# Stick-breaking attention: one block of 128 keys per step against pairs of keys with one logarithm and one decay per pair

## The chip, the cores and the metric

The kernel runs on the 8 cores of one Trainium2 chip. Every core runs the same program on its own data, with no traffic between cores. The metric is the device time in microseconds (us) of the slowest core.

## The reference

One decoder layer over 4 sequences of 8192 tokens plus 16 meta tokens, width 1024, 8 heads of 128. A combined projection gives q, k, v, an attention gate, and the input and the gate of a linear recurrence (RG-LRU). The attention is stick-breaking and strictly causal:

```python
z = einsum('bhqd,bhkd->bhqk', qi, kh) * scale
log_beta = log_sigmoid(z)
log_1m = where(mask, log_beta - z, 0.0)
suffix = cumsum(log_1m, axis=3, reverse=True) - log_1m
w = where(mask, exp(log_beta + suffix), 0.0)
out = einsum('bhqk,bhkd->bhqd', w, vh)
```

With e = exp(z) and L = ln(1 + e), log_1m is -L, and the weight of a key is e times exp of minus the sum of L over this key and all later allowed keys. The attention output and the recurrence output are each RMS-normalised and gated, then one output projection, an RMS norm and the residual follow.

## The kernel before

Each core has one sequence and every other block of 128 queries: 32 query blocks of its own (NQ), against up to 65 blocks of 128 keys (NBK). Four stages follow each other, with a join of all engines between them:

1. Projection (`proj_*`, from line 250): 17 tiles of up to 4 token blocks; x is loaded, normalised, transposed and multiplied. K, V, Q and the gate go to DRAM (`KTs`, `Vs`, `Qs`, `Gs`). V is stored by one DMA per tile (line 268), in runs of up to 1 KB.
2. Recurrence (`lru_*`), result to DRAM (`Ls`).
3. Attention (lines 1016 to 1280).
4. Output projection (`out_*`, from line 1316): for each of the 32 query blocks, SP loads the block of `Ls` (`lb`) and the residual; PE multiplies the attention block, held in SBUF as `attg`, into `YA` and `lb` into `YL`; DVE, ACT and POOL finish the norm and the residual.

In the attention, eight groups G of four query blocks (512 columns of queries) per head make 64 groups. A group walks its key blocks `kb` from the latest to the first; one step handles one block of 128 keys (on the partitions) by up to 512 queries. A step whose keys lie on the diagonal has fewer columns (`col0`) or a mask (`diag`). The list `its` has 2368 steps in the order written out by hand: groups follow each other, and the last six steps of one are interleaved with the first six of the next. One step, by function:

- `scores` (PE, line 1116): Z = K Q, one matmul into PSUM (five Z buffers).
- `expz` (ACT, line 1175): E = exp(Z), fp32 in SBUF.
- `mask_e` (DVE, line 1221, only diagonal steps).
- `softplus` (ACT, line 1190; 1187 for the two earliest key blocks): Lb = ln(1 + E), bf16.
- `suffix` (PE, lines 1127 and 1134): two more matmuls add to Z minus the sum of Lb within the block (triangle) and minus the sum over the later blocks, from the running sum SL.
- `carry` (DVE, line 1237): SL_next = SL + Lb, bf16. POOL zeroes SL at the start of each group (lines 1104, 1105).
- `weights` (ACT, line 1199): Wt = exp(Z), bf16. `mask_w` (DVE, line 1245) masks it on diagonal steps.
- `values` (PE, line 1148): O += V Wt.

At a group's end ACT squares O (line 1204), PE sums the squares over partitions (line 1155), DVE adds them to `ssacc` (line 1258) and writes the gated O to `attg` (line 1262). Each engine works through its own list in order; ACT's is:

```python
for i in range(n + 1):
    if i + 1 < n:
        expz(i + 1)
    if i < n:
        softplus(i)
    if i >= 1:
        weights(i - 1)
```

SP loads K, Q, V and the gate of a whole head into one of two buffer sets (lines 1088 to 1096).

Of the kernel before, what the change touches and what calls it, by code (L numbers as in the profile page):

```python
# [12 lines left out]
D = 1024  # L13
NCH = 8
H = 8
N_META = 16
EPS = 1e-6
NV = 88
QSCALE = float(1.0 / np.sqrt(128.0))


def build(SEQ):
# [28 lines left out]
    Vs = nc.dram_tensor("Vs", [H, 128, NBK, 128], BF16).ap()  # L51
# [17 lines left out]
    ssacc = nc.alloc_sbuf_tensor("ssacc_s", [128, NQ], F32)  # L69
# [92 lines left out]
    with ExitStack() as es:  # L162
# [71 lines left out]
        def proj_sp():  # L234
# [20 lines left out]
            for ti in range(NT):  # L255
# [5 lines left out]
                if ti == 0:  # L261
                    for gi in range(4, 8):
# [5 lines left out]
                sp.dma_start(out=Vs.rearrange("h p k d -> p h k d")[:, :, b0:b0 + nb, :],  # L268
                             in_=vst[sl][:, :, :nb, :]).then_inc(s_vst[sl], 16)
# [187 lines left out]
        def proj_dve():  # L457
# [22 lines left out]
            for ti in range(NT):  # L480
# [8 lines left out]
                for bi in range(nb):  # L489
                    for half in range(2):  # L490
                        dve.wait_ge(s_pv1, v + 1)
                        if bi == 0 and half == 0 and ti >= 2:
                            dve.wait_ge(s_vst[sl], 16 * (ti // 2))
# [520 lines left out]

    with ExitStack() as es_outer:
        attg = es_outer.enter_context(nc.sbuf_tensor("attg", [128, H, MYT], BF16))
        s_attg = sem("attg")
        s_ssa = sem("ssacc")

        with ExitStack() as es:  # L1020
            KT = [es.enter_context(nc.sbuf_tensor(f"KT{i}", [128, TOK], BF16)) for i in range(2)]
            Vh = [es.enter_context(nc.sbuf_tensor(f"Vh{i}", [128, NBK, 128], BF16)) for i in range(2)]
            Qh = [es.enter_context(nc.sbuf_tensor(f"Qh{i}", [128, MYT], BF16)) for i in range(2)]
            Gh = [es.enter_context(nc.sbuf_tensor(f"Gh{i}", [128, MYT], BF16)) for i in range(2)]
            NZ = 5
            E = [es.enter_context(nc.sbuf_tensor(f"E{i}", [128, 512], F32)) for i in range(2)]
            Lb = [es.enter_context(nc.sbuf_tensor(f"Lb{i}", [128, 512], BF16)) for i in range(3)]
            Wt = [es.enter_context(nc.sbuf_tensor(f"Wt{i}", [128, 512], BF16)) for i in range(3)]
            SL = [es.enter_context(nc.sbuf_tensor(f"SL{i}", [128, 512], BF16)) for i in range(4)]
            sqb = [es.enter_context(nc.sbuf_tensor(f"sqb{i}", [128, 512], BF16)) for i in range(2)]  # L1030
            Z = [es.enter_context(nc.psum_tensor(f"Z{i}", [128, 512], F32)) for i in range(NZ)]
            O = [es.enter_context(nc.psum_tensor(f"O{i}", [128, 512], F32)) for i in range(2)]
            SSB = es.enter_context(nc.psum_tensor("SSB", [128, 512], F32))
# [3 lines left out]
            s_qh = [sem(f"qh{i}") for i in range(2)]  # L1037
            s_gh = [sem(f"gh{i}") for i in range(2)]
            s_z = sem("z")
            s_e = sem("e")  # L1040
            s_em = sem("em")
            s_l = sem("l")
            s_c = sem("c")
            s_sl0 = sem("sl0")
            s_sl = sem("sl")
            s_w = sem("w")
            s_wm = sem("wm")
            s_pv = sem("pv")
            s_sqb = sem("sqb")
            s_ssb = sem("ssb")  # L1050


            glist = []
            for h in range(H):
                for G in range(NG):
                    j0 = 4 * G
                    kb_max = 2 * (j0 + 3) + 2
                    grp = []
                    for kb in range(kb_max, -1, -1):
                        jj_min = max(j0, (kb - 1) // 2) if kb >= 2 else j0  # L1060
                        grp.append(dict(h=h, G=G, j0=j0, kb=kb, col0=(jj_min - j0) * 128,
                                        diag=kb % 2 == 0 and kb >= 2 and (kb - 2) // 2 >= j0,
                                        first=kb == kb_max, last=kb == 0, gi=h * NG + G, sli=kb_max - kb))
                    glist.append(grp)
            its = []
            for g, A in enumerate(glist):
                head_len = 6 if g > 0 else 0
                T = min(6, len(A) - 6) if g + 1 < len(glist) else 0
                its += A[head_len:len(A) - T]
                for q in range(6 if T else 0):  # L1070
                    if q < T:
                        its.append(A[len(A) - T + q])
                    its.append(glist[g + 1][q])
            n = len(its)

            ndiag = [0]
            ncar = [0]
            prev = []
            seen = {}
            for i, it in enumerate(its):  # L1080
                ndiag.append(ndiag[-1] + (1 if it["diag"] else 0))
                ncar.append(ncar[-1] + (0 if it["last"] else 1))
                prev.append(seen[it["gi"]] if it["gi"] in seen else -1)
                seen[it["gi"]] = i
            end = seen
            mine = [[i for i in range(n) if its[i]["gi"] == g] for g in range(H * NG)]

            def att_sp():
                for h in range(H):
                    s = h % 2  # L1090
                    if h >= 2:
                        sp.wait_ge(s_attg, NG * (h - 1))
                    sp.dma_start(out=KT[s][:], in_=KTs[h, :, :]).then_inc(s_kT[s], 16)
                    sp.dma_start(out=Qh[s][:], in_=Qs[h, :, :]).then_inc(s_qh[s], 16)
                    sp.dma_start(out=Vh[s][:], in_=Vs[h, :, :, :]).then_inc(s_vh[s], 16)
                    sp.dma_start(out=Gh[s][:], in_=Gs[h, :, :]).then_inc(s_gh[s], 16)

            def att_pool():
                for g in range(H * NG):
                    base = (g % 2) * 2  # L1100
                    if g >= 2:
                        pool.wait_ge(s_c, end[g - 2] + 1)
                        pool.wait_ge(s_sl, ncar[end[g - 2] + 1])
                    pool.memset(SL[base][:, :], 0.0).then_inc(s_sl0, 1)  # L1104
                    pool.memset(SL[base + 1][:, :], 0.0).then_inc(s_sl0, 1)

            def att_pe():
                def scores(i):
                    it = its[i]
                    c0, hs, q0 = it["col0"], it["h"] % 2, it["j0"] * 128  # L1110
                    if it["first"] and it["G"] == 0:
                        pe.wait_ge(s_kT[hs], 16 * (it["h"] // 2 + 1))
                        pe.wait_ge(s_qh[hs], 16 * (it["h"] // 2 + 1))
                    if i >= NZ:
                        pe.wait_ge(s_w, i - NZ + 1)
                    pe.matmul(Z[i % NZ][:, c0:512], lhsT=KT[hs][:, it["kb"] * 128:(it["kb"] + 1) * 128],  # L1116
                              rhs=Qh[hs][:, q0 + c0:q0 + 512], start=True, stop=False,
                              skip_group_check=True).then_inc(s_z, 1)

                def suffix(i):  # L1120
                    it = its[i]
                    c0 = it["col0"]
                    cur = (it["gi"] % 2) * 2 + it["sli"] % 2
                    oc0 = c0 + 128 if it["diag"] else c0
                    pe.wait_ge(s_l, i + 1)
                    pe.wait_ge(s_e, i + 1)
                    m = pe.matmul(Z[i % NZ][:, c0:512], lhsT=trineg, rhs=Lb[i % 3][:, c0:512], start=False,  # L1127
                                  stop=not oc0 < 512, skip_group_check=True)
                    if oc0 < 512:
                        if it["first"]:  # L1130
                            pe.wait_ge(s_sl0, 2 * (it["gi"] + 1))
                        else:
                            pe.wait_ge(s_sl, ncar[prev[i] + 1])
                        m = pe.matmul(Z[i % NZ][:, oc0:512], lhsT=onesneg, rhs=SL[cur][:, oc0:512], start=False,  # L1134
                                      stop=True, skip_group_check=True)
                    m.then_inc(s_c, 1)
# [368 lines left out]
```

## Time and profile before

| | us |
|---|---|
| median of 2 runs | 6155.33 (6146.79 to 6163.87) |
| the profiled execution, its own time | 6046.78 |
| its span on the slowest core (core 7) | 6045.7 |
| spans of the 8 cores | 6016.8 to 6045.7 |
| busy time: PE 4107.8, ACT 4690.0, DVE 2254.9, POOL 352.9 | |

The profile is one execution of the program, shown for its slowest core. PE is TensorE, PEld its weight loads, DVE VectorE, ACT ScalarE, POOL GpSimd, SP the queue that issues the DMAs. In a timeline row the first number is the start and the second the length, both in us; in square brackets stands how long the engine was idle before it and what ended that. Two rows of one engine can overlap: the distance of their starts is what one costs in a full queue. In a row of groups the numbers behind the bar are busy us and the mean ns of one. PEclk is the granted TensorE clock as a share of 2.4 GHz.

### The profile page before, as it was taken

To read this page: it belongs to the slowest core of one execution; us is meant where nothing else is said; L and a number is where in the kernel's file an instruction comes from. 1 tells how busy PE (TensorE), PEld (TensorE's weight loads), DVE (VectorE), ACT (ScalarE), POOL (GpSimd) and SP (SyncE) were. 2 spreads that over 40 slices of the span, in tenths; PEclk is the share of its full clock that TensorE was granted. 3 is DMA by queue.
4 is the path that set the end of the run, shared out by engine and by line. 5 is a ranking of instruction groups with operands and counts; after the bars stand their busy time and mean duration, and the time that the engine had idled before them with its cause. 6 is when DMAs were issued, how large, how long until landed. Compare 5 with 4: busy or idle time off the path is not lost.

```text
span 6045.7 us, 99984 instructions; the slowest of 8 cores (6016.8 to 6045.7 us)
## 1 busy us (share of the span) xinstructions
PE 4107.8 (68%) x19280; PEld 1821.1 (30%) x19280; DVE 2254.9 (37%) x4921; ACT 4690.0 (78%) x9693; POOL 352.9 (6%) x589
## 2 busy tenths in 40 slices
PE   6888883555555546676667776677676677676587
PEld 3454552222222222222222222222222222222233
DVE  2222224666666653333333333333233333333244
ACT  4444445666666659999999999999999999999711
POOL 0000000000000000000000000000000000000133
PEclk9999996777777779999999999999999999999888
DMA  6322323111111020010010010010010010000244
GB/s 194 97 103 99 104 79 101 37 37 38 38 37 38 28 90 1 1 43 1 1 43 1 1 43 1 1 43 1 1 43 1 1 43 1 1 1 1 67 139 129
DMA packets 172414, 262.12 MB, mean 43 GB/s; under 512 B 47040, under 2 KB 126272, under 8 KB 167616
## 3 DMA queue, kind: packets, MB, share of 16 engines
q1 hardware_dynamic: 171840, 255.73, 12.5%
q8 instruction: 206, 3.38, 0.2%
q14 instruction: 368, 3.01, 0.2%
HBM read 179.68 MB, written 76.02 MB: 42 GB/s over the span
## 4 chain that ended last, share of the span: by engine, by line
ACT 40%; PE 28%; issue 20%; DMA 4%; DVE 4%; ACTq 2%; POOL 1%; DVEq 0%; SPq 0%; POOLq 0%
ACT Lb L1190 20%; ACT E L1175 6%; PE Z L1127 4%; PE PV L353 3%; PE O L1148 3%; PE PC L765 2%; PE PK L339 2%; PE Z L1134 2%; PE PK L377 2%; ACT Wt L1199 2%; PE Z L1116 2%; PE PX L758 2%; DVE SL L1237 2%; DMA xtA<-xs 1%; ACT At L877 1%
## 5 line engine op out<-in xcount | busy, mean ns | idle before, releaser
L1237 DVE TENSOR_TENSOR SL<-SL,Lb 128x512 bf16<-128x512 bf16 (+3 forms) x2304 | 928.8, 403 | 2078.9 <-ACT Lb L1190 2039.8
L1175 ACT ACTIVATE E<-Z 128x512 f32<-128x512 f32 (+3 forms) x2368 | 1631.5, 689 | 24.1 <-PE Z L1116 19.1
L1190 ACT ACTIVATE Lb<-E 128x512 bf16<-128x512 f32 (+3 forms) x2240 | 1631.3, 728 | 6.7 <-DVE SL L1237 4.0
L1199 ACT ACTIVATE Wt<-Z 128x512 bf16<-128x512 f32 (+3 forms) x2368 | 1624.5, 686 | 5.9 <-PE O L1148 3.9
L1127 PE MATMUL Z<-Lb,cbf_s 128*128 128x512 bf16 (+3 forms) x2368 | 870.0, 367 | 929.8 <-ACT Lb L1190 846.6
L1148 PE MATMUL O<-Wt,Vh 128*128 128x512 bf16 (+3 forms) x2368 | 871.8, 368 | 56.1 <-ACT Wt L1199 14.1
L1116 PE MATMUL Z<-Qh,KT 128*128 128x512 bf16 (+3 forms) x2368 | 876.0, 370 | 17.1 <-DMA Qh<-Qs 17.0
L1134 PE MATMUL Z<-SL,cbf_s 128*128 128x512 bf16 (+3 forms) x2304 | 847.2, 368 | 0.2
L1127 PEld LDWEIGHTS Z<-Lb,cbf_s 128*128 128x128 bf16 x2368 | 227.3, 96 | 1826.4 <-issue 1813.7
L1148 PEld LDWEIGHTS O<-Wt,Vh 128*128 128x128 bf16 x2368 | 229.4, 97 | 448.4 <-issue 399.6
L339 PE MATMUL PK<-uTA,Wb1a 128*128 128x512 bf16 (+1 forms) x1088 | 254.1, 390 | 58.0 <-ACT kst L425 50.8
L758 PE MATMUL PX<-uTB,Wb1b 128*128 128x512 bf16 (+1 forms) x1088 | 289.7, 417 | 2.2 <-ACT uTB L841 1.3
L739 PE MATMUL TPB<-cbf_s,ubB 128*128 128x128 bf16 x520 | 65.8, 306 | 311.4 <-ACT ubB L834 311.4
L1116 PEld LDWEIGHTS Z<-Qh,KT 128*128 128x128 bf16 x2368 | 230.1, 97 | 120.4 <-issue 32.5
L377 PE MATMUL PK<-uTA,Wb1a 128*128 128x256 bf16 (+1 forms) x2176 | 243.2, 268 | 30.3 <-DVE gst L509 27.7
L765 PE MATMUL PC<-xlb,Dg 128*128 128x512 bf16 (+1 forms) x544 | 147.8, 398 | 157.7 <-ACT xlb L861 157.7
L1134 PEld LDWEIGHTS Z<-SL,cbf_s 128*128 128x128 bf16 x2304 | 222.5, 97 | 86.1 <-issue 7.9
L1370 ACT ACTIVATE junkO<-yt 128x1024 bf16<-128x1024 f32 x32 | 33.8, 1058 | 267.7 <-DVE yt L1410 267.7
L353 PE MATMUL PV<-Wb1a,uTA 128*128 128x512 bf16 x1040 | 231.1, 380 | 0.0
L1104 POOL MEMSET SL<- 128x512 bf16 x64 | 33.5, 524 | 3240.0 <-PE Z L1134 3202.0
L377 PEld LDWEIGHTS PK<-uTA,Wb1a 128*128 128x128 bf16 x2176 | 200.0, 99 | 74.4 <-issue 50.6
L440 ACT ACTIVATE qst<-PK 128x256 bf16<-128x256 f32 (+1 forms) x136 | 50.4, 372 | 214.6 <-PE PK L377 214.4
(106 smaller groups left out, 4547.4 us busy)
## 6 DMA issues: line engine op xcount, KB each, us to landing
xtA<-xs SPq DMA_DIRECT2D x65, 512.0 KB, 6.8
xtB<-xs SPq DMA_DIRECT2D x65, 512.0 KB, 5.9
KT<-KTs SPq DMA_DIRECT2D x8, 2080.0 KB, 8.3
Vh<-Vs SPq DMA_DIRECT2D x8, 2080.0 KB, 15.5
stgA<-w_in SPq DMA_DIRECT2D x8, 2048.0 KB, 13.0
KTs<-kst SPq DMA_DIRECT2D x16, 1024.0 KB, 4.2
Vs<-vst SPq DMA_DIRECT2D x16, 1024.0 KB, 4.3
xr<-xs SPq DMA_DIRECT2D x32, 512.0 KB, 4.7
```

The lines of the kernel that those rows point to most:

```text
L339: m = pe.matmul(PK[g % 3][:, :TW], lhsT=Wb[:, c, 1024 + h * 128:1024 + (h + 1) * 128], rhs=rhs, start=c == 0, stop=c == NCH - 1, skip_grou ...
L353: m = pe.matmul(PV[v % 3][:, :], lhsT=uT[:, c, bi, :], rhs=Wb[:, c, 2048 + half * 512:2048 + (half + 1) * 512], start=c == 0, stop=c == NC ...
L377: m = pe.matmul(o, lhsT=Wb[:, c, col0 + h * 128:col0 + (h + 1) * 128], rhs=rhs, start=c == 0, stop=c == NCH - 1, skip_group_check=True)
L758: m = pe.matmul(PX[p][:, :TW], lhsT=Wb[:, c, cc * 128:(cc + 1) * 128], rhs=rhs, start=c == 0, stop=c == NCH - 1, skip_group_check=True)
L1116: pe.matmul(Z[i % NZ][:, c0:512], lhsT=KT[hs][:, it["kb"] * 128:(it["kb"] + 1) * 128], rhs=Qh[hs][:, q0 + c0:q0 + 512], start=True, stop=F ...
L1127: m = pe.matmul(Z[i % NZ][:, c0:512], lhsT=trineg, rhs=Lb[i % 3][:, c0:512], start=False, stop=not oc0 < 512, skip_group_check=True)
L1134: m = pe.matmul(Z[i % NZ][:, oc0:512], lhsT=onesneg, rhs=SL[cur][:, oc0:512], start=False, stop=True, skip_group_check=True)
L1148: pe.matmul(O[gi % 2][:, c0:512], lhsT=Vh[hs][:, it["kb"], :], rhs=Wt[i % 3][:, c0:512], start=it["first"], stop=it["last"], skip_group_ch ...
L1175: act.activation(out=E[i % 2][:, c0:512], in_=Z[i % NZ][:, c0:512], func=AF.Exp).then_inc(s_e, 1)
L1190: act.activation(out=Lb[i % 3][:, c0:512], in_=E[i % 2][:, c0:512], func=AF.Ln, bias=1.0).then_inc(s_l, 1)
L1199: act.activation(out=Wt[i % 3][:, c0:512], in_=Z[i % NZ][:, c0:512], func=AF.Exp).then_inc(s_w, 1)
L1237: dve.tensor_tensor(out=SL[nxt][:, c0:512], in0=SL[cur][:, c0:512], in1=Lb[i % 3][:, c0:512], op=ALU.add).then_inc(s_sl, 1)
```

## The change

Attention only is rewritten, with what it needs around it.

- A step now handles a pair of key blocks' worth, 256 keys: partition p has keys 2p and 2p+1 of the 256 (K is read with a step of two for each parity, V is stored token by token so that both parities can be loaded side by side). The first key block stays a single step. There are 1152 pair steps and 64 single ones.
- ACT takes exp of both parities in one instruction of up to 2x512 columns; then one logarithm of X = (1+e0)(1+e1), and one exp R of the running log sum, per pair of keys.
- DVE makes F = min(e0,cap)+1, G = min(e1,cap)·F, W0 = min(e0,cap)·R and W1 = G·R. POOL makes X = G + F.
- The suffix sum stays in one PSUM bank per stream (C): `trineg` adds this step's sums, ACT reads it, then `restneg` adds the rest of the step's total. SL, `carry`, the zeroing and `mask_w` are gone.
- Two query groups, one of each of two streams, alternate step by step, through the whole attention.
- At a group's end the squares are added up by POOL in fp32 (`acc`), and the gated O goes to DRAM (`As`); the output stage loads it block by block (`la`), as `lb`. Q and the gate are loaded by group, not by head.
- V is stored by one DMA per token block, in runs of 256 bytes.

The diff, cut to its core:

```diff
@@ projection, att_sp
-                sp.dma_start(out=Vs.rearrange("h p k d -> p h k d")[:, :, b0:b0 + nb, :],
-                             in_=vst[sl][:, :, :nb, :]).then_inc(s_vst[sl], 16)
+                for bi in range(nb):
+                    sp.dma_start(out=Vs.rearrange("h t d -> t h d")[(b0 + bi) * 128:(b0 + bi + 1) * 128, :, :],
+                                 in_=vst[sl][:, :, bi, :]).then_inc(s_vst[sl], 16)
@@ attention
+            NE, NF, NGB, NXB, NL, NR, NW = 6, 2, 5, 2, 3, 3, 3
+            its = [it for two in zip(*streams) for it in two]
@@ att_pool
+                def product(i):
...
+                    pool.wait_ge(s_g, pi + 1)
+                    if pi >= NXB:
+                        pool.wait_ge(s_l, pair_at[pi - NXB] + 1)
+                    pool.tensor_tensor(out=X[pi % NXB][:, c0:512], in0=Gb[pi % NGB][:, c0:512], in1=F[pi % NF][:, c0:512],
+                                       op=ALU.add).then_inc(s_x, 1)
...
+                for k in range(-3, n + 4):
+                    if 0 <= k + 3 < n:
+                        product(k + 3)
+                    if 0 <= k - 4 < n:
+                        square_sum(k - 4)
@@ att_pe
+                for k in range(-5, n + 2):
+                    if 0 <= k - 1 < n:
+                        rest(k - 1)
+                    if 0 <= k + 5 < n:
+                        scores(k + 5)
+                    if 0 <= k - 2 < n:
+                        values(k - 2)
+                    if 0 <= k + 1 < n:
+                        suffix(k + 1)
@@ att_act
+                        act.activation(out=E[i % NE][:, :, c0:512], in_=Z[i % 2][:, :, c0:512],
+                                       func=AF.Exp).then_inc(s_e, 1)
...
+                        act.activation(out=Lb[i % NL][:, c0:512], in_=X[pi % NXB][:, c0:512],
+                                       func=AF.Ln).then_inc(s_l, 1)
...
+                    act.activation(out=R[i % NR][:, c0:512], in_=C[it["st"]][:, c0:512], func=AF.Exp).then_inc(s_r, 1)
...
+                for k in range(-4, n + 3):
+                    if 0 <= k + 4 < n:
+                        expz(k + 4)
+                    if 0 <= k + 1 < n:
+                        logs(k + 1)
+                    if 0 <= k < n:
+                        decay(k)
+                    if 0 <= k - 3 < n:
+                        square(k - 3)
@@ att_dve
+                    if pi >= NF:
+                        dve.wait_ge(s_x, pi - NF + 1)
+                    dve.tensor_scalar(out=F[pi % NF][:, c0:512], in0=E[i % NE][:, 0, c0:512], scalar1=ECAP, scalar2=1.0,
+                                      op0=ALU.min, op1=ALU.add).then_inc(s_f, 1)
...
+                    dve.scalar_tensor_tensor(out=Gb[pi % NGB][:, c0:512], in0=E[i % NE][:, 1, c0:512], scalar=ECAP,
+                                             in1=F[pi % NF][:, c0:512], op0=ALU.min, op1=ALU.mult).then_inc(s_g, 1)
...
+                        dve.scalar_tensor_tensor(out=Wt[i % NW][:, 0, c0:512], in0=E[i % NE][:, 0, c0:512], scalar=ECAP,
+                                                 in1=R[i % NR][:, c0:512], op0=ALU.min, op1=ALU.mult)
...
+                    dve.tensor_tensor(out=Wt[i % NW][:, 1, c0:512], in0=Gb[pi % NGB][:, c0:512], in1=R[i % NR][:, c0:512],
+                                      op=ALU.mult).then_inc(s_w, 1)
...
+                for k in range(-3, n + 4):
+                    if 0 <= k - 4 < n:
+                        group_end(k - 4)
+                    if 0 <= k + 3 < n:
+                        mask(k + 3)
+                        one_plus(k + 3)
+                    if 0 <= k - 1 < n:
+                        weight0(k - 1)
+                    if 0 <= k + 3 < n:
+                        second(k + 3)
+                    if 0 <= k - 1 < n:
+                        weight1(k - 1)
@@ out_sp, out_pe
+                    sp.dma_start(out=la[s][:, :, :],
+                                 in_=As.rearrange("c p t -> p c t")[:, :, j * 128:(j + 1) * 128]).then_inc(s_la[s], 16)
...
+                        if hh == 0:
+                            pe.wait_ge(s_la[s], 16 * (j // 2 + 1))
-                            m = pe.matmul(YA[s][hh][:, :], lhsT=attg[:, h, j * 128:(j + 1) * 128],
+                            m = pe.matmul(YA[s][hh][:, :], lhsT=la[s][:, h, :],
```

## Rows read from the trace of the kernel before

**Rows 1.** Busy time of each engine in the attention and in the output stage.

```profile
core 7: us, PE busy (x) PEld busy (x) DVE busy (x) ACT busy (x) POOL busy (x), PEclk, DMA share, GB/s
...
2219.00:5698.30 3479.30, 2414.37 (x9664) 917.58 (x9664) 1091.10 (x2944) 3382.93 (x7169) 63.34 (x128) 0.97 0.04 16
5698.30:6045.70 347.40, 258.93 (x1024) 107.20 (x1024) 138.51 (x176) 45.28 (x80) 115.68 (x129) 0.83 0.47 146
```

**Rows 2.** Groups of instructions in the attention, full width.

```profile
L1190 ACT ACTIVATE Lb<-E 128x512 bf16<-128x512 f32 x1856 | 1464.4, 789 | 0.2
L1237 DVE TENSOR_TENSOR SL<-SL,Lb 128x512 bf16<-128x512 bf16 x1920 | 816.6, 425 | 1870.2 <-ACT Lb L1190 1837.3 <-ACT Lb L1187 32.6
L1116 PE MATMUL Z<-Qh,KT 128*128 128x512 bf16 x1984 | 768.5, 387 | 0.0
```

**Rows 3.** Timeline of ACT in the attention.

```profile
5401.06 0.68 ACT L1190 ACTIVATE Lb<-E 128x512 bf16<-128x512 f32 x1
5401.58 0.65 ACT L1199 ACTIVATE Wt<-Z 128x512 bf16<-128x512 f32 x1
5402.06 0.66 ACT L1175 ACTIVATE E<-Z 128x512 f32<-128x512 f32 x1
5402.53 0.70 ACT L1190 ACTIVATE Lb<-E 128x512 bf16<-128x512 f32 x1
```

**Rows 4.** Timeline of ACT in the projection, 1024 columns from PSUM.

```profile
389.08 1.94 ACT L398 ACTIVATE uTA<-TPA 128x1024 bf16<-128x1024 bf16 x2
```

**Rows 5.** Timeline of DVE in the recurrence.

```profile
1027.72 0.42 DVE L955 TENSOR_TENSOR T<-T,tm_s 128x256 f32<-128x256 f32 x1
1028.06 0.69 DVE L958 TENSOR_TENSOR Vt<-At 128x512 f32<-128x512 f32 x1
1028.92 0.69 DVE L962 SCALAR_TENSOR_TENSOR Vt<-Vt,tht 128x512 f32<-128x512 f32 x1 [0.17 <-DVE Vt L958]
1029.53 0.28 DVE L966 SCALAR_TENSOR_TENSOR Gsg<-tgt,PG 128x128 f32<-128x128 f32 x1
```

**Rows 6.** Timeline of DVE in the output stage, one input from SBUF.

```profile
5714.09 5.48 DVE L1396 CAST Wo<-stgO 128x512 bf16<-128x512 f32 x16 [15.82 <-DMA stgO<-w_out]
```

**Rows 7.** Groups of POOL instructions, by shape.

```profile
L1391 POOL TENSOR_TENSOR ot<-ot,xr 128x1024 f32<-128x1024 f32 x32 | 75.2, 2349 | 53.1 <-DVE ot L1416 53.1
L1384 POOL TENSOR_SCALAR ssy<-ssy 128x1 f32<-128x1 f32 x32 | 6.1, 190 | 170.7 <-ACT junkO L1370 170.7
```

**Rows 8.** Timeline of the recurrence; only its DVE and POOL rows stand here.

```profile
1117.76 1.29 DVE L983 TENSOR_TENSOR_SCAN Hs<-At,Hs,Vt 128x512 f32<-128x512 f32 x1 [0.17 <-DVE Vt L978]
1117.79 0.55 POOL L709 TENSOR_TENSOR ssB<-ssB,cst_s 128x1 f32<-128x1 f32 x1
...
1118.97 0.66 DVE L978 TENSOR_TENSOR Vt<-T,Vt 128x512 f32<-128x512 f32 x1
...
1119.19 0.86 POOL L709 TENSOR_TENSOR ssB<-ssB,cst_s 128x1 f32<-128x1 f32 x1
...
1119.81 1.29 DVE L983 TENSOR_TENSOR_SCAN Hs<-At,Hs,Vt 128x512 f32<-128x512 f32 x1 [0.17 <-DVE Vt L978]
...
1120.13 0.95 POOL L706 TENSOR_SCALAR ssB<-ssB 128x1 f32<-128x1 f32 x1
```

**Rows 9.** Timeline of the projection; only a DVE and a POOL row stand here.

```profile
380.84 0.75 DVE L464 TENSOR_SCALAR ubA<-xtA,ssA 128x1024 bf16<-128x1024 f32 x1 [0.92 <-POOL ssA L291]
...
381.16 0.49 POOL L288 TENSOR_SCALAR ssA<-ssA 128x1 f32<-128x1 f32 x1 [0.49 <-ACT junkA L391]
```

**Rows 10.** Waits in the output stage: us in total, times, longest us.

```profile
PE YL L1355 <- DMA lb<-Ls: 53.0, 16, 3.6
```

**Rows 11.** DMA issues of the output stage: count, KB each, median us to landing.

```profile
lb<-Ls SPq DMA_DIRECT2D x30, 256.0 KB, 3.9
```

**Rows 12.** Timeline of SP's queue in the projection.

```profile
456.71 0.38 SPq L268 DMA_DIRECT2D Vs<-vst  x1
...
475.35 3.07 SPq L250 DMA_DIRECT2D xtA<-xs  x4
```

More of the change, by code:

```diff
@@ L521, in build @@
         stores = [(ti + 1) // 2 if i else (ti + 2) // 2 for i in range(2) for ti in [NT - 1]]
+        vstores = [sum(tiles[ti][1] for ti in range(NT) if ti % 2 == i) for i in range(2)]
         qstores = [sum(1 for ti in range(NT) if ti % 2 == i and my_blocks(*tiles[ti])) for i in range(2)]
@@ L1028, in build @@
[L1028 to L1031, printed above, removed]
+            Qg = [[es.enter_context(nc.sbuf_tensor(f"Qg{a}{b}", [128, 512], BF16)) for b in range(2)] for a in range(2)]
@@ L1054, in build @@
+            streams = [[], []]
+            ngroup = [0, 0]
             for h in range(H):
[L1055 to L1064, printed above, removed]
@@ L1085, in build @@
-            end = seen
-            mine = [[i for i in range(n) if its[i]["gi"] == g] for g in range(H * NG)]
+                if not it["last"]:
+                    pair_at.append(i)
+                npair.append(npair[-1] + (not it["last"]))
+                ndiag.append(ndiag[-1] + it["diag"])
+                nrest.append(nrest[-1] + (not it["last"]))
+                nend.append(nend[-1] + it["last"])
+            ends = [i for i in range(n) if its[i]["last"]]
+            end_of = {(its[i]["st"], its[i]["gn"]): e for e, i in enumerate(ends)}
@@ L1098, in att_pool @@
-            def att_pool():
[L1099 to L1105, printed above, removed]
+                    sp.dma_start(out=Vh[s][:, 0, :], in_=Vs[h, 0:128, :]).then_inc(s_vh[s], 16)
@@ new lines, in att_sp @@
+                for gn in range(2):
+                    for st in range(2):
+                        queries(st, gn)
+                    if gn == 0:
+                        heads(0)
+                heads(1)
+                for e, i in enumerate(ends):
+                    it = its[i]
+                    st, gn, q0 = it["st"], it["gn"], it["j0"] * 128
+                    sp.wait_ge(s_attg, e + 1)
+                    sp.dma_start(out=As[it["h"], :, q0:q0 + 512], in_=ast[st][gn % 2][:]).then_inc(s_as[st][gn % 2], 16)
+                    if gn + 2 < ngroup[st]:
+                        queries(st, gn + 2)
+                    if (e + 1) % NG == 0 and it["h"] + 2 < H:
+                        heads(it["h"] + 2)
@@ L1109, in scores @@
                     it = its[i]
[L1110 to L1118, printed above, removed]
+                    c0, hs, st, gn, sb = it["col0"], it["h"] % 2, it["st"], it["gn"], it["sb"]
@@ L1129, in suffix @@
[L1129 to L1136, printed above, removed]
+                    if i >= 2:
+                        pe.wait_ge(s_r, i - 1)
@@ new lines, in suffix, with rest @@
+                    pe.matmul(C[st][:, c0:512], lhsT=trineg, rhs=Lb[i % NL][:, c0:512], start=it["first"], stop=it["last"],
+                              skip_group_check=True).then_inc(s_tri, 1)
+                def rest(i):
+                    it = its[i]
+                    c0, st = it["col0"], it["st"]
+                    if it["last"]:
+                        return
+                    pe.wait_ge(s_r, i + 1)
+                    pe.matmul(C[st][:, c0:512], lhsT=restneg, rhs=Lb[i % NL][:, c0:512], start=False, stop=False,
+                              skip_group_check=True).then_inc(s_rest, 1)
@@ L1215, in att_dve, with mask @@
             def att_dve():
-                def mask_e(i):
+                def mask(i):
                     it = its[i]
@@ L1300, in build @@
             s_coA = sem("coA")
+            s_la = [sem(f"la{i}") for i in range(2)]
+            s_accb = sem("accb")
+            s_ssa = sem("ssacc")
             s_msa = sem("msa")
```

372 lines of the change are left out of this document (200 added, 172 removed).

## The prediction

> **What bounds the kernel now.** I read the page's shares first, then the busy times by stage. The attention takes 3479.3 us of the span of 6045.7, and in it ACT is busy 3382.9 us, 97%, while DVE is busy 31% and POOL 2% [rows 1]. So ACT bounds this stage, and the change lies almost wholly in it. The groups say the same: the logarithm waited 0.2 us in 1856 executions, whereas DVE's running sum waited 1870 us, nearly all of it for that logarithm [rows 2]. The timeline gives what a step costs: from one logarithm to the next it is 1.47 us for three instructions of ACT, 0.52 for the logarithm and about 0.48 for each exp [rows 3]. Two steps, that is 256 keys, cost 2.94 us. The other three stages are touched only at their edges.
>
> **What the change makes of ACT.** The counts follow from the loops: 1152 pair steps, of which 960 have the full 512 query columns and 64 each have 384, 256 and 128, and 64 single steps. A full pair costs ACT one exp of 1024 columns, one logarithm and one exp of 512. Two instructions over 1024 columns from PSUM took 1.94 us, so the wide exp costs about 0.95 [rows 4]; with 0.52 and 0.48 [rows 3] a pair is 1.95 us instead of 2.94. 960 x 1.95 = 1872; the narrow steps scale by columns to 201, the single ones with the squares to 125 (64 x 1.96). ACT needs about 2200 us in place of 3380. If ACT still set the pace, the stage would win 1180 us.
>
> **What it makes of DVE.** The running sum (0.43 us per step, in bf16) goes; four instructions in fp32 come. In a full queue a 512-column instruction with two SBUF inputs costs 0.61 us and a 256-column one 0.34, by the distance of starts [rows 5]; 128 and 384 columns then cost 0.20 and 0.47. F has one input, and the nearest row is the cast at 5.48 / 16 = 0.34 us [rows 6]. A full pair is 3 x 0.61 + 0.34 = 2.17 us: 2083 us for 960. The narrow pairs add 64 x 3.65 = 234, the 256 masks of 2x128 columns 256 x (0.34 + 0.17 for the wait of F on the mask) = 131, the single weights 39, the gated O at group ends 42. DVE: 2529 us. So DVE passes ACT; by DVE alone the stage would still win some 930 us.
>
> **What it makes of POOL.** X = G + F is a new addition of two fp32 tiles. The nearest row is 2.349 us at 1024 columns; a one-column instruction takes 0.19 [rows 7]. 512 columns therefore take between 1.17 (half) and 0.19 + (2.349 - 0.19) / 2 = 1.27. I take 1.27, as it lets the fixed part stand. 960 x 1.27 = 1219, narrow ones 140, the 64 sums of squares 81: 1440 us. Alone it would hide under DVE.
>
> **Whether DVE and POOL run side by side.** This decides. One column takes POOL 0.55 us in L709 where nothing holds it (at 1117.79, when it read just ahead of a DVE scan) and 0.19 us in a TENSOR_SCALAR [rows 7, 8]. The one that began at 1119.19 beside a DVE addition took 0.86. That of 1120.13 began 0.32 us into a DVE scan, took 0.95 instead of 0.19 (L706), and ended at 1121.08, when the scan ended at 1121.10 [rows 8]. In the projection one began at 381.16 beside a single-input DVE instruction, SBUF to SBUF, took 0.49, and ended at 381.65, when DVE's ended at 381.59 [rows 9]. So POOL's reads stand still while DVE runs either form, and go through almost at once when it ends. All four new DVE instructions are of these two forms. The opposite direction, a long POOL addition holding DVE up, is not in the trace: its only long one runs beside DVE instructions that read PSUM. Bounds for what POOL takes from DVE per full pair: 0 and the whole 1.27. I take 1.13: the reads that POOL needs a port for fill most of its time, and about 0.14 of the 0.19 of fixed part can pass while it waits. The value lies near the upper end because the port must be one and the same in both directions.
>
> The Trainium skill, page "SBUF — State Buffer", section "Who interferes with whom", says that a DVE instruction with two SBUF inputs or in a two-port mode and a GpSimd instruction that reads SBUF exclude each other, and that whoever comes first keeps the ports for the whole instruction. The rows agree for DVE holding POOL; for POOL holding DVE no row speaks. By its "whole instruction" the hold would be 1.27, not 1.13, which would add 0.14 x 1216 = 170 us.
>
> **The sum.** A full pair: 2.17 + 1.13 = 3.30 us against 2.94 before. 960 x 3.30 = 3168. The rest: DVE 234 + 131 + 39 + 42 = 446, POOL 140 + 81 - 0.14 x 256 = 185, together 631. With 20 us for the first loads, as now, the stage takes about 3820 us, against 3479: +341. It would be even at a pair of 2.90 us: (3479 - 40 - 20 - 631) / 960.
>
> PE does six matmuls per pair instead of eight. At 0.387 us each in the records [rows 2] that is 2.3 us, below 3.3. It works in order: `rest` waits for the decay, and behind it stand scores, values and the triangle; but scores run five steps and exp four steps ahead, and DVE has three steps of E in hand, so a latency of one or two us stays covered. That cover goes if slots are shorter than about 2 us. The two X and two F buffers let POOL lag one to two steps, so POOL can't starve for long: F of the next step but one waits for it.
>
> Edges. In the output stage a load `la` of 256 KB comes ahead of `lb` on SP's queue, of the same shape. `lb` lands after 3.9 us [rows 11] and was waited for 16 times, 53 us in all [rows 10]: every second block hangs on it. There the first product used to run before `lb` had landed and now waits for `la`, and both share the DMA engines. I take 2.5 us x 16 = 40; bounds 0 and 32 x 3.9 = 125. V's stores become 65 of 256 KB in short runs; four at 3.9 us (the row of `lb`, of the same size and run) are 16 us, inside the 18.6 us from V's store to the next loads of x [rows 12]: 0, at worst 16 x 2 = 30. Loads of a head are hidden as before. The squares' sum over partitions at the start of the output stage lies under the load of the weights: 0.
>
> In all +381 us. On the profiled execution's 6046.8 that gives 6428. The median of the runs shown is 109 us above that execution, and I carry that over: 6155 + 381 = 6536 us, 6% slower.
>
> **Rivals.**
> - POOL hardly holds DVE up, it fills gaps that DVE leaves anyway, and DVE is the bound. Attention about 2530 + 70 for latencies = 2600, total 6155 - 879 + 40 = 5316. It decides wherever the hold is under some 0.6 us per pair: 20 + 631 + 960 x 2.77 = 3310, in total 6026. For it: the scan at 1117.76 took its usual 1.29 us although POOL had come first [rows 8]. Against it: that POOL instruction reads one column, no row puts a long POOL read beside such a DVE instruction, and the opposite blocking is plain [rows 8, 9]. Chance 0.20, with all that lies in between under 6030.
> - POOL holds the port for two thirds, 0.75 to 0.85 us: a pair of 2.92 to 3.02, attention 3440 to 3540, total near 6155 to 6255. No difference to be measured. Chance 0.10.
> - Handing over costs on both sides: whole durations follow each other, 3 x 0.69 + 0.42 + 1.27 = 3.76, and 3.9 with a wake-up. Attention 4250 to 4400, total 6960 to 7110. For it: after a cross-engine wait DVE rows show a gap of 0.17 [rows 5]. Against: POOL goes on within 0.1 us of DVE's end. With the middle ground above 6700: chance 0.15.
> - The forecast, 6350 to 6700: chance 0.55.
>
> **Numbers.** Faster by over 2% 0.20, within 2% 0.10, slower by over 2% 0.70; 2% is about what a measurement of this kernel can tell from no change. The range 5950 to 6900 holds the forecast's 0.55, the 0.10 of no difference, some 0.10 of the costly hand-over and 0.05 of the partly faster ones.
>
> **What would show it.** Right: in the changed kernel's attention ACT is busy 60% or less; POOL's additions last far over 1.27 us each in the record, as they include waiting; DVE's four instructions come to more than 2.17 us per pair, with a gap or a lengthened one beside each POOL addition; a pair takes 3.2 to 3.4 us. Wrong: a pair near 2.2 us with DVE back to back, at undisturbed durations beside POOL; or ACT waiting on PE with DVE idle, which would be a latency I take as covered. The output stage should be 20 to 60 us longer, the projection unchanged.

## The result, and the profile after

The changed kernel is slower: the ratio is 1.0387 (95% interval 1.0332 to 1.0441). The medians are 6311.25 us (11 runs) against 6126.95 us (10 runs), but in some executions of a kernel the cores of a die show a lower clock and take longer, and the ratios here, unlike the medians, leave those out. By the ratio the kernel before stands at 6311.25 / 1.0387 = 6076 us, so the change costs about 235 us, where +381 was forecast. The profiled execution took 6347.03 us.

Busy time by stage, which answers to [rows 1]; first core 7, the slowest core of before, then core 0, the slowest of after:

```profile
core 7: us, PE busy (x) PEld busy (x) DVE busy (x) ACT busy (x) POOL busy (x), PEclk, DMA share, GB/s
0.00:929.00 929.00, 756.52 (x4824) 439.88 (x4824) 205.96 (x367) 422.23 (x910) 61.22 (x137) 0.97 0.37 111
...
2224.00:5912.10 3688.10, 2220.37 (x7104) 661.00 (x7104) 3623.04 (x4992) 2328.07 (x3713) 1680.95 (x1216) 0.86 0.05 17
...
core 0: us, PE busy (x) PEld busy (x) DVE busy (x) ACT busy (x) POOL busy (x), PEclk, DMA share, GB/s
0.00:965.50 965.50, 805.54 (x4761) 461.73 (x4824) 205.97 (x367) 421.12 (x910) 61.80 (x137) 0.89 0.36 107
2290.00:5982.70 3692.70, 2175.80 (x6963) 657.67 (x7104) 3623.71 (x4992) 2323.59 (x3713) 1681.49 (x1216) 0.86 0.05 17
5982.70:6346.00 363.30, 247.75 (x1035) 105.84 (x1056) 142.30 (x178) 45.18 (x80) 116.37 (x128) 0.88 0.55 162
```

The attention takes 3688 us on core 7 and 3693 on core 0, against 3479. In it DVE is busy 98% and ACT 63%: DVE is now the full engine, as ACT was before. Core against core (7 with 7) the span grew by 229 us, from 6045.7 to 6274.6: 209 in the attention, 15 in the output stage (6274.6 - 5912.1 = 362.5 against 347.4), 3 in the recurrence and 2 in the projection. Core 0 ends 71 us after core 7, and nearly all of that is there before the attention starts (2290 against 2224): its TensorE clock was granted at 0.89 of full speed in the projection, where core 7 had 0.97 of it, and at 0.72 against 0.76 in the recurrence. The change touches these stages only in V's stores, which core 7 has too, so I don't count the 71 us as its work (run 3 below has the same stores, and there all eight cores start the attention between 2218 and 2242 us). The accounting goes by core 7 and by stages.

The groups of the attention, full width, which answer to [rows 2, 7]:

```profile
L1303 DVE TENSOR_SCALAR F<-E 128x512 f32<-128x512 f32 x960 | 1289.3, 1343 | 11.6 <-DVE E L1289 11.6
L1327 DVE SCALAR_TENSOR_TENSOR Wt<-E,R 128x512 bf16<-128x512 f32 x960 | 713.3, 743 | 1.0 <-issue 0.3 <-ACT R L1261 0.2
L1336 DVE TENSOR_TENSOR Wt<-Gb,R 128x512 bf16<-128x512 f32 x960 | 667.8, 696 | 0.0
L1314 DVE SCALAR_TENSOR_TENSOR Gb<-E,F 128x512 f32<-128x512 f32 x960 | 651.3, 678 | 0.1
L1289 DVE TENSOR_TENSOR E<-E,cf_s 128x256 f32<-128x256 f32 x256 | 254.4, 994 | 20.3 <-ACT E L1234 20.3
...
L1134 POOL TENSOR_TENSOR X<-Gb,F 128x512 f32<-128x512 f32 x960 | 1437.5, 1497 | 1628.1 <-DVE Gb L1314 1628.1
```

F has one input and should be the shortest of the four; it is recorded with 1343 ns, twice as long as the others. DVE waits for nobody (11.6 us in 960 executions). So what holds it does not appear as a wait: it is inside an instruction. The mask (L1289) is recorded long as well, 994 ns, and run 3 below has it at 440: on masked steps it comes where F comes on the others. The timeline of one pair in the middle of the attention (core 0, DVE, ACT and POOL) shows where:

```profile
4501.31 0.68 DVE L1336 TENSOR_TENSOR Wt<-Gb,R 128x512 bf16<-128x512 f32 x1
4501.60 1.52 POOL L1134 TENSOR_TENSOR X<-Gb,F 128x512 f32<-128x512 f32 x1 [1.69 <-DVE Gb L1314]
4501.92 1.49 DVE L1303 TENSOR_SCALAR F<-E 128x512 f32<-128x512 f32 x1
4502.09 1.02 ACT L1234 ACTIVATE E<-Z 128x1024 f32<-128x1024 f32 x1 [1.19 <-DVE Wt L1336]
4503.01 0.62 ACT L1252 ACTIVATE Lb<-X 128x512 bf16<-128x512 f32 x1
4503.32 0.68 DVE L1327 SCALAR_TENSOR_TENSOR Wt<-E,R 128x512 bf16<-128x512 f32 x1
4503.53 0.59 ACT L1261 ACTIVATE R<-C 128x512 f32<-128x512 f32 x1
4503.92 0.68 DVE L1314 SCALAR_TENSOR_TENSOR Gb<-E,F 128x512 f32<-128x512 f32 x1
...
4505.13 1.49 DVE L1303 TENSOR_SCALAR F<-E 128x512 f32<-128x512 f32 x1
```

POOL's addition starts while DVE still works on W1, and is held back itself: it is 1.52 us long, against 1.26 undisturbed (run 6). When W1 ends (4501.99), F hardly moves while POOL goes on; F ends at 4503.41, 0.29 us after POOL (4503.12). From one F to the next a pair is 3.21 us: F takes 4503.32 - 4501.92 = 1.40 of it, the other three 0.60 each. An undisturbed F costs 0.33 to 0.34, so POOL's addition takes 1.06 to 1.07 us from DVE. ACT waits 1.19 us per pair for W1, as only then a buffer of E is free for the next exp.

Waits and DMA issues of the output stage, which answer to [rows 10, 11]:

```profile
PE YA L1452 <- DMA la<-As: 99.9, 16, 25.5
...
la<-As SPq DMA_DIRECT2D x32, 256.0 KB, 3.7
```

### The profile page after: what moved, and what is told of

It is laid out like the page before. It is cut to its first block, busy times and chain, and to the rows that moved or that the text cites. A ratio compares the mean times of both kernels' runs of the same rounds, so it can differ in the third digit from the quotient of the medians.

```text
span 6346.0 us, 82529 instructions; the slowest of 8 cores (6263.0 to 6346.0 us)
## 1 busy us (share of the span) xinstructions
PE 3937.1 (62%) x16463; PEld 1591.6 (25%) x16752; DVE 4791.3 (76%) x6971; ACT 3630.8 (57%) x6237; POOL 1973.1 (31%) x1676
## 4 chain that ended last, share of the span: by engine, by line
DVE 40%; issue 20%; PE 20%; ACT 11%; DMA 4%; DVEq 2%; POOL 1%; ACTq 1%; another core or an unknown queue 0%; SPq 0%; POOLq 0%
DVE F L1303 18%; DVE Wt L1336 11%; DVE Gb L1314 5%; PE PV L354 4%; PE PX L760 3%; DVE E L1289 2%; PE PK L340 2%; PE PK L378 2%; PE PC L767 2%; DVE Wt L1327 2%; DMA xtA<-xs 1%; PE YA L1452 1%; ACT xlb L863 1%; PE PG L794 1%; ACT ubB L836 1%
## 5 line engine op out<-in xcount | busy, mean ns | idle before, releaser
L1134 POOL TENSOR_TENSOR X<-Gb,F 128x512 f32<-128x512 f32 (+3 forms) x1152 | 1592.8, 1383 | 2005.6 <-DVE Gb L1314 2005.6
L1234 ACT ACTIVATE E<-Z 128x1024 f32<-128x1024 f32 (+3 forms) x1152 | 1096.6, 952 | 1253.0 <-DVE Wt L1336 1208.3
L1303 DVE TENSOR_SCALAR F<-E 128x512 f32<-128x512 f32 (+3 forms) x1152 | 1357.5, 1178 | 46.4 <-DVE E L1289 46.2
L1183 PE MATMUL C<-Lb,cbf_s 128*128 128x512 bf16 (+3 forms) x1171 | 480.7, 411 | 1070.3 <-ACT Lb L1252 944.1
L1327 DVE SCALAR_TENSOR_TENSOR Wt<-E,R 128x512 bf16<-128x512 f32 (+3 forms) x1152 | 803.7, 698 | 1.4 <-issue 0.6
L1173 PE MATMUL Z<-Qg,KT 128*128 128x512 bf16 (+3 forms) x2265 | 748.1, 416 | 28.4 <-DMA KT<-KTs 19.4
L1336 DVE TENSOR_TENSOR Wt<-Gb,R 128x512 bf16<-128x512 f32 (+3 forms) x1152 | 747.4, 649 | 0.0
L1314 DVE SCALAR_TENSOR_TENSOR Gb<-E,F 128x512 f32<-128x512 f32 (+3 forms) x1152 | 731.9, 635 | 1.3 <-issue 0.7
L1261 ACT ACTIVATE R<-C 128x512 f32<-128x512 f32 (+3 forms) x1216 | 674.2, 554 | 0.7 <-PE C L1183 0.7
L1252 ACT ACTIVATE Lb<-X 128x512 bf16<-128x512 f32 (+3 forms) x1088 | 635.5, 584 | 0.5 <-POOL X L1134 0.4
L1192 PE MATMUL C<-Lb,cbf_s 128*128 128x512 bf16 (+3 forms) x1143 | 476.6, 417 | 65.2 <-ACT R L1261 61.2
L1289 DVE TENSOR_TENSOR E<-E,cf_s 128x256 f32<-128x256 f32 x256 | 254.4, 994 | 20.3 <-ACT E L1234 20.3
```

What stands on the lines that cost most here:

```text
L1134: pool.tensor_tensor(out=X[pi % NXB][:, c0:512], in0=Gb[pi % NGB][:, c0:512], in1=F[pi % NF][:, c0:512], op=ALU.add).then_inc(s_x, 1)
L1173: m = pe.matmul(Z[i % 2][:, par, c0:512], lhsT=KT[hs][:, k0:k0 + 255:2], rhs=q, start=True, stop=True, skip_group_check=True)
L1183: pe.matmul(C[st][:, c0:512], lhsT=trineg, rhs=Lb[i % NL][:, c0:512], start=it["first"], stop=it["last"], skip_group_check=True).then_inc( ...
L1234: act.activation(out=E[i % NE][:, :, c0:512], in_=Z[i % 2][:, :, c0:512], func=AF.Exp).then_inc(s_e, 1)
L1252: act.activation(out=Lb[i % NL][:, c0:512], in_=X[pi % NXB][:, c0:512], func=AF.Ln).then_inc(s_l, 1)
L1261: act.activation(out=R[i % NR][:, c0:512], in_=C[it["st"]][:, c0:512], func=AF.Exp).then_inc(s_r, 1)
```

## The experiments

The theory: POOL's addition of two SBUF operands holds a port that DVE's next instruction needs, whichever that is, for some 1.1 us. The rivals: DVE is slow for want of something else (the latency of the loop G to X to logarithm to R to weight), or only F's form suffers. All edits are to the changed kernel. Each kernel was run beside the kernel before on the same chip; where no ratio is given, the edited kernel ran once. "Stage" is the attention on its slowest core.

**1. The addition on DVE** (`add_dve`, timed against the kernel before). The same addition, with the same waits, at the end of DVE's step in place of POOL's list:

```diff
@@ att_pool
-                    if 0 <= k + 3 < n:
-                        product(k + 3)
@@ att_dve
+                    dve.tensor_tensor(out=X[pi % NXB][:, c0:512], in0=Gb[pi % NGB][:, c0:512], in1=F[pi % NF][:, c0:512],
+                                      op=ALU.add).then_inc(s_x, 1)
...
+                    if 0 <= k + 3 < n:
+                        product(k + 3)
```

> The addition X = G + F moves from POOL to the end of DVE's step. Theory (POOL's read of two tiles and DVE's instructions exclude each other): F falls back to about 0.42 us, a pair costs DVE 0.34 + 4 x 0.61 = 2.78 us against 3.21 in the changed kernel, attention about 3250 us against 3690, in all some 3.5% faster than the kernel before. Rival 1 (F's form is slow by itself, whatever POOL does): F stays near 1.4 us, a pair 3.8, slower than the changed kernel by 9%. Rival 2 (the way of X over POOL to the logarithm is a latency that sets the pace): faster too, to 2.8; the run idle_add tells it apart.

Measured: 5907.36 us against 6068.24, ratio 0.9727 (0.9696 to 0.9759). The stage is 3282.0 us. DVE's timeline:

```profile
4001.14 0.42 DVE L1301 TENSOR_SCALAR F<-E 128x512 f32<-128x512 f32 x1
4001.47 0.68 DVE L1325 SCALAR_TENSOR_TENSOR Wt<-E,R 128x512 bf16<-128x512 f32 x1
...
4003.28 0.68 DVE L1345 TENSOR_TENSOR X<-Gb,F 128x512 f32<-128x512 f32 x1
4003.88 0.42 DVE L1301 TENSOR_SCALAR F<-E 128x512 f32<-128x512 f32 x1
```

DVE does five instructions in 2.74 us, where it did four in 3.21. On DVE itself the addition costs 0.60 us, on POOL it costs DVE 1.07. With this one move the change is faster than the kernel before.

**2. The addition without its reader** (`idle_add`). The logarithm reads G and waits for G; POOL still adds, and nothing but the reuse of F waits for the sum. This leaves ln(1+e0) out of the result.

```diff
-                    act.wait_ge(s_x, pi + 1)
+                    act.wait_ge(s_g, pi + 1)
...
-                        act.activation(out=Lb[i % NL][:, c0:512], in_=X[pi % NXB][:, c0:512],
-                                       func=AF.Ln).then_inc(s_l, 1)
+                        act.activation(out=Lb[i % NL][:, c0:512], in_=Gb[pi % NGB][:, c0:512],
+                                       func=AF.Ln, bias=1.0).then_inc(s_l, 1)
```

> The logarithm reads G (as ln(1+G), so the sum leaves the term ln(1+e0) out); POOL still adds G + F into X, which nobody but the release of F waits for. Port theory: a pair stays at 3.21 us (3.15 to 3.25), F at about 1.34 us. Latency rival: with the logarithm free of POOL, a pair falls towards DVE's own 2.15 us.

**3. No addition** (`no_add`). As 2, and POOL's addition is left out too. F's buffer is then released by G instead of by the addition (`s_g` for `s_x` in F's wait), so this run takes away both the addition and the wait for it; run 5 keeps the wait.

> As idle_add, but POOL's addition is left out as well (the sum leaves ln(1+e0) out). Port theory: F 0.42 us, a pair 2.15 to 2.25 us, DVE in one row without gaps, attention about 2600 us. If something else holds DVE (a wait for ACT or PE), a pair stays above 2.6.

Measured: 6373.0 us with the idle addition (stage 3688.9), 5257.89 without it (stage 2645.7). DVE's F in the kernel with it, pair after pair:

```profile
4002.81 1.49 DVE L1303 TENSOR_SCALAR F<-E 128x512 f32<-128x512 f32 x1
...
4006.03 1.48 DVE L1303 TENSOR_SCALAR F<-E 128x512 f32<-128x512 f32 x1
```

DVE in the kernel without it, and its masks:

```profile
4001.29 0.42 DVE L1301 TENSOR_SCALAR F<-E 128x512 f32<-128x512 f32 x1
4001.62 0.68 DVE L1325 SCALAR_TENSOR_TENSOR Wt<-E,R 128x512 bf16<-128x512 f32 x1
...
4003.43 0.42 DVE L1301 TENSOR_SCALAR F<-E 128x512 f32<-128x512 f32 x1
...
L1287 DVE TENSOR_TENSOR E<-E,cf_s 128x256 f32<-128x256 f32 x256 | 112.6, 440 | 18.6 <-ACT E L1232 18.6
```

Without the addition a pair is 2.14 us, DVE back to back. Taking the sum out of the loop changed nothing (a stage of 3689 against 3693, a pair of 3.22), so the latency rival is refuted; taking the addition away gave 3689 - 2646 = 1043 us, 1.09 per full pair. The whole loss, and more, is this one instruction's.

**4. The addition on a quarter of the columns** (`idle_quarter`). As 2, but POOL adds columns 384 to 511 alone.

```diff
-                    pool.tensor_tensor(out=X[pi % NXB][:, c0:512], in0=Gb[pi % NGB][:, c0:512], in1=F[pi % NF][:, c0:512],
+                    pool.tensor_tensor(out=X[pi % NXB][:, 384:512], in0=Gb[pi % NGB][:, 384:512], in1=F[pi % NF][:, 384:512],
```

> As idle_add (the logarithm reads G, the sum leaves ln(1+e0) out), but POOL adds only the last 128 of the 512 columns. If POOL keeps the port only while it reads, the hold shrinks with the columns: 1.06 us at 512 gives about 0.27 to 0.35 at 128, a pair 2.4 to 2.5 us. If a fixed part holds it as well, the pair is longer than 2.5; if DVE pays a fixed price for every change of hands, near 2.8.

Measured: 5549.14 us, stage 2912.1. Rows of DVE and of POOL:

```profile
4006.67 0.67 DVE L1303 TENSOR_SCALAR F<-E 128x512 f32<-128x512 f32 x1
4007.27 0.68 DVE L1327 SCALAR_TENSOR_TENSOR Wt<-E,R 128x512 bf16<-128x512 f32 x1
...
4009.07 0.67 DVE L1303 TENSOR_SCALAR F<-E 128x512 f32<-128x512 f32 x1
...
4006.49 0.58 POOL L1134 TENSOR_TENSOR X<-Gb,F 128x128 f32<-128x128 f32 x1 [1.55 <-DVE Gb L1314]
```

The pair is 2.40 us, and F costs 0.60: a hold of 0.27. For 384 columns more it grew by 0.80 us, 2.1 ns a column, which is what POOL needs per column, (2.349 - 0.190) / 1024 = 2.1 ns from [rows 7]. 128 x 2.1 = 0.27 and 512 x 2.1 = 1.08: at these two sizes the hold is the part of POOL's instruction that grows with the columns, and its fixed part costs DVE nothing.

**5. An instruction of POOL that reads nothing** (`idle_memset`). As 2, with a memset of the same 512 columns for the addition.

```diff
-                    pool.tensor_tensor(out=X[pi % NXB][:, c0:512], in0=Gb[pi % NGB][:, c0:512], in1=F[pi % NF][:, c0:512],
-                                       op=ALU.add).then_inc(s_x, 1)
+                    pool.memset(X[pi % NXB][:, c0:512], 1.0).then_inc(s_x, 1)
```

> As idle_add (the logarithm reads G, the sum leaves ln(1+e0) out), but POOL writes the constant 1 over the 512 columns of X and reads nothing. If only reads exclude each other: F near 0.42 us, a pair 2.15 to 2.2. If F, which uses both of DVE's ways into SBUF, is also held by POOL's writes, F grows by up to the 0.5 us of the memset and a pair to 2.6.

Measured: 5318.67 us, stage 2705.3. A stretch of DVE and of POOL:

```profile
4000.30 0.68 DVE L1335 TENSOR_TENSOR Wt<-Gb,R 128x512 bf16<-128x512 f32 x1
4000.91 0.46 DVE L1302 TENSOR_SCALAR F<-E 128x512 f32<-128x512 f32 x1
4001.29 0.67 DVE L1326 SCALAR_TENSOR_TENSOR Wt<-E,R 128x512 bf16<-128x512 f32 x1
...
4003.09 0.46 DVE L1302 TENSOR_SCALAR F<-E 128x512 f32<-128x512 f32 x1
...
4000.56 0.53 POOL L1134 MEMSET X<- 128x512 f32 x1 [1.66 <-ACT Lb L1251]
```

The memset runs beside W1 at its own 0.53 us and is nearly over when F starts; F costs 0.38 in place of 0.33, and the pair is 2.18. So a POOL instruction at this place, with the same semaphores and a write of the same size, is nearly free, and W1 does not mind it. Whether F would be held by the write is not settled: the two overlapped for 0.18 us only. So for F the runs don't tell whether the addition holds it by its reads alone or by its write too.

**6. Another DVE instruction beside the addition** (`held_weight`). DVE's order in a step becomes G, F, W0, W1, so that W0, with two SBUF inputs, comes where F was.

```diff
@@ att_pool
-                    if 0 <= k + 3 < n:
-                        product(k + 3)
+                    if 0 <= k + 2 < n:
+                        product(k + 2)
@@ att_dve
+                    if 0 <= k + 2 < n:
+                        second(k + 2)
+                    if 0 <= k + 3 < n:
...
-                    if 0 <= k + 3 < n:
-                        second(k + 3)
-                    if 0 <= k - 1 < n:
```

> The changed kernel with another order of DVE's step: G one step later and ahead of F, then the two weights, so that POOL's addition falls beside W0 instead of F; the work is the same. Port theory: now W0 is the long one (about 1.7 us in place of 0.74) and F is back at 0.42, and a pair is 3.2 us as before. Rival (only F's form is held up): F 0.42, W0 0.7 and a pair of 2.2 to 2.3.

Measured: 6292.86 us, stage 3684.0. Rows of DVE and of POOL:

```profile
4002.97 0.41 DVE L1303 TENSOR_SCALAR F<-E 128x512 f32<-128x512 f32 x1
4003.30 1.76 DVE L1327 SCALAR_TENSOR_TENSOR Wt<-E,R 128x512 bf16<-128x512 f32 x1
4004.99 0.68 DVE L1336 TENSOR_TENSOR Wt<-Gb,R 128x512 bf16<-128x512 f32 x1
...
4006.19 0.41 DVE L1303 TENSOR_SCALAR F<-E 128x512 f32<-128x512 f32 x1
...
4003.25 1.26 POOL L1134 TENSOR_TENSOR X<-Gb,F 128x512 f32<-128x512 f32 x1 [1.96 <-DVE Gb L1314]
```

F is back at 0.33, and W0 costs 1.69 instead of 0.60: the same 1.09 moved to another instruction, and the pair stays at 3.22. Here POOL starts 0.05 us ahead of W0 and keeps its undisturbed 1.26. The hold belongs to the pair of engines, not to F's form, and another order of DVE's list did not dodge it: DVE is full, so some instruction always stands beside the addition.

**7. F on ACT, X on DVE** (`f_act`). ACT makes F = e0 + 1 (an Identity with bias 1, so the cap on e0 is left out of F); DVE makes X, as in run 1; the mask is one step earlier, at the end of DVE's step. ACT's new line:

```diff
+                    act.activation(out=F[pi % NF][:, c0:512], in_=E[i % NE][:, 0, c0:512], func=AF.Identity,
+                                   bias=1.0).then_inc(s_f, 1)
```

> F = 1 + e0 by ACT (Identity with bias 1; F leaves the cap of e0 out), X by DVE. Counted from rows: DVE 4 x 0.61 = 2.44 us a pair, ACT 1.95 + 0.52 = 2.47, both nearly full; a pair 2.5 to 2.6, attention about 2920 us, 8 to 9% faster than the kernel before. If the two engines wait for each other at this tightness, a pair of 2.8 and no gain over add_dve.

Measured: 5651.9 us against 6068.24, ratio 0.9324 (0.9289 to 0.936): 6.8%, not the 8 to 9 expected. The stage is 3051.4, not about 2920. One pair of ACT, and ACT's longest wait in the stage:

```profile
4001.23 1.39 ACT L1232 ACTIVATE E<-Z 128x1024 f32<-128x1024 f32 x1
4002.13 1.00 ACT L1264 ACTIVATE Lb<-X 128x512 bf16<-128x512 f32 x1
4002.65 0.97 ACT L1273 ACTIVATE R<-C 128x512 f32<-128x512 f32 x1
4003.13 1.01 ACT L1246 ACTIVATE F<-E 128x512 f32<-128x512 f32 x1
4003.64 1.40 ACT L1232 ACTIVATE E<-Z 128x1024 f32<-128x1024 f32 x1
...
ACT F L1246 <- DVE E L1303: 237.3, 256, 2.1
```

ACT now costs 2.41 us per pair by the distance of starts, and DVE's four two-input instructions 2.44: both are full, so the steady pair is as priced (2.44 and 2.47). What was missed are the diagonal steps, where ACT, now without slack, waits 237 us for masks.

**8. F on ACT in every second pair, G and R in bf16** (`f_split_bf`). Only in pairs off the diagonal, so that no mask stands between; the cap on e0 is left out of F there.

```diff
-            Gb = [es.enter_context(nc.sbuf_tensor(f"Gb{i}", [128, 512], F32)) for i in range(NGB)]
+            Gb = [es.enter_context(nc.sbuf_tensor(f"Gb{i}", [128, 512], BF16)) for i in range(NGB)]
...
-            R = [es.enter_context(nc.sbuf_tensor(f"R{i}", [128, 512], F32)) for i in range(NR)]
+            R = [es.enter_context(nc.sbuf_tensor(f"R{i}", [128, 512], BF16)) for i in range(NR)]
...
+            onact = [not its[i]["last"] and not its[i]["diag"] and npair[i] % 2 == 0 for i in range(n)]
```

> X by DVE, F by ACT in every second undiagonal pair (without the cap there), G and R in bf16, so that W1 = G R has bf16 operands throughout. Counted: DVE 0.61 x 3 + 0.34 for W1 + half of 0.34 = 2.34 us a pair, ACT 1.95 + half of 0.52 = 2.21; a pair 2.35 to 2.5, attention 2850 to 2950 us, 9 to 11% faster than the kernel before. If bf16 does not speed W1 up: DVE 2.6, some 6%.

Measured: 5525.86 us against 6096.12, ratio 0.9091 (0.9012 to 0.917). The stage is 2882.5. DVE:

```profile
3499.96 0.42 DVE L1320 TENSOR_SCALAR F<-E 128x512 f32<-128x512 f32 x1
3500.29 0.68 DVE L1347 SCALAR_TENSOR_TENSOR Wt<-E,R 128x512 bf16<-128x512 f32 x1
3500.89 0.68 DVE L1334 SCALAR_TENSOR_TENSOR Gb<-E,F 128x512 bf16<-128x512 f32 x1
3501.50 0.41 DVE L1356 TENSOR_TENSOR Wt<-Gb,R 128x512 bf16<-128x512 bf16 x1
3501.83 0.68 DVE L1367 TENSOR_TENSOR X<-Gb,F 128x512 f32<-128x512 bf16 x1
...
3504.58 0.42 DVE L1320 TENSOR_SCALAR F<-E 128x512 f32<-128x512 f32 x1
```

Two pairs take 4.62 us, 2.31 each. Only W1, whose operands are now all bf16, became shorter (0.33 instead of 0.60); G and W0 still read E in fp32 and stayed at 0.60. This version is 9% faster than the kernel before.

## Why the prediction was right, and where its sizes were off

- **Sign and mechanism.** Slower was forecast, with POOL's addition holding DVE up as the cause. Runs 2 and 3 show that cause: the addition alone is worth 1043 us of the attention. Without it the stage would have won 833 us (3479 to 2646). Runs 4 and 6 show that it scales with POOL's columns and meets a two-input DVE instruction as it meets F.
- **DVE's own time**, 2.17 us per full pair: 2.14 measured without the addition.
- **The hold**, forecast at 1.13 us between bounds of 0 and 1.27: 1.07. The fixed part that passes at no cost was taken as 0.14 us from one-column rows; it is the whole 0.19 (1.27 - 1.07 = 0.20). Together with DVE's own time the pair is 3.21, not 3.30, which is 0.09 x 960 = 86 us of the error. It is the largest single one.
- **The hold by the page's rule.** The Trainium skill, page "SBUF — State Buffer", section "Who interferes with whom", has the first comer keep the ports for the whole instruction. The trace agrees that each side holds the other (F 1.40 us instead of 0.33, POOL 1.52 instead of 1.26); with 1.07 us held of an instruction of 1.26, it does not agree on the length. What the runs show is that the two exclude each other. That a port of SBUF is what they share is inferred; no run here shows the port itself.
- **The rest of the stage**, 631 us: 3693 - 20 - 960 x 3.21 = 591 on core 0, 586 on core 7. Runs do not split it, except that the group ends without the addition wait 45 us (for R and for the squares) which the hold had covered.
- **The attention** in sum: +209 instead of +341.
- **POOL's additions** were to last far over 1.27 us, as they would stand waiting. They last 1.50 in the mean (1.52 in the timeline): POOL loses only 0.26 us to W1, and DVE then does most of the waiting.
- **The output stage**, forecast +40, between 20 and 60: +15 on core 7, and 15 to 38 over the eight cores, with a median of 18. So the band was missed on five cores and met on three. Waits for `la` are 99.9 us in place of 53.0 for `lb`. 25.5 of them are the wait before the first product, and most of that passes under the load of the weights, for which the same product waited 22.4 us before. Most, not all: on core 7 the first product now starts 27.6 us into the stage (5939.69 - 5912.1), against 21.4 (5719.72 - 5698.3), and that is 6 of the 15 us. The other 9 are 0.6 us per second block, where 2.5 was forecast.
- **ACT**, counted as 2200 us and at most 60% busy: 2324 us, 63%. The records run to the end of each instruction, so a pair is 0.92 + 0.52 + 0.59 = 2.03 busy where the forecast's distances gave 1.95, and the squares at group ends had been left out. It cost nothing, as ACT waits.
- **V's stores**, 0: the projection is 929 us against 927 on the same core.
- **The total.** 6311 lies inside the range, but just under the band of 6350 to 6700 that the forecast gave its own case, and 225 us under its 6536. Two things make that up. The change costs 235 us, where 381 stood: 146 us. The other 79 are the base: the forecast started from 6155 us, the median of two executions, 109 us above the profiled one, and expected the same distance for the changed kernel. The ratio puts the kernel before at 6076, and the changed kernel's median lies 36 us below its own profiled execution (6347). The 109 us were no property of the kernel.
- **The break-even** at 2.90 us per pair held. A pair is 0.31 us above it, 298 us in 960 pairs; less the 43 by which the rest came out shorter and the 40 that the break-even reserves for the output stage, that is 215, and the attention grew by 209.
- **Two readings of the rows** were loose. POOL's L709 at 1117.79 starts 0.03 us behind DVE's scan (1117.76), so [rows 8] don't show that POOL had come first there; and the gap of 0.17 us in [rows 5] follows an instruction of DVE itself, not a wait for another engine. Both stand as evidence for rivals, and no term of the sum rests on them.
- **The rivals.** POOL hardly holding DVE (5316 us) is refuted by run 3, which is what that case would have been like: 5257.89. The costly hand-over (3.76 to 3.9 us) is refuted by the timeline, where F ends only 0.29 us after POOL though it needs 0.42 alone, so that it goes on before POOL's record has ended. Two thirds of the addition (0.75 to 0.85 us) is refuted by 1.07.

## What to carry to other kernels

An engine's busy share doesn't say whether work moved to it is free: POOL was at 2% in the attention of the kernel before, and still an addition there cost DVE 1.07 us, more than the 0.60 that DVE needs to do it itself. Price POOL work that reads two SBUF operands beside a full DVE as columns times POOL's rate, added to DVE's time; then compare with DVE's own price. This is shown for an fp32 addition of 128 and of 512 columns beside fp32 reads of DVE. And when DVE waits for nothing, compare the recorded length of each instruction with the same shape elsewhere: a hold hides in the length.

## What was not expected of the hardware

- The hold is proportional to POOL's columns at the two sizes measured, 2.1 ns each in fp32 (0.27 us at 128, 1.07 at 512), with no fixed part, although the instruction has one of 0.19 us.
- A single-input fp32 DVE instruction (F) is held just as long as one with two SBUF inputs (1.07 and 1.09 us).
- A POOL memset of 512 columns takes 0.53 us, runs beside a two-input DVE instruction, and costs the F behind it 0.05 us.
- ACT's records are longer where it works without a break, in run 7 (the wide exp 1.39 us against 1.02, the logarithm 1.00 against 0.62), while the distance of starts stays what it was (0.90 against 0.92, and 0.52 in both). The record's length is not the price there.
